# A DiT block on eight cores: late modulation tiles on POOL's DMA queue, a four-slot weight ring with raw weights in place, and another order within the values rounds

### What is the reference?

```python
def reference(x, c, ctx, c_ctx, w_ada, b_ada, w_in, ...):          # DEPTH = 1, x 512 x 2048, ctx 256 x 2048
    m  = adaln(c, w_ada[l], b_ada[l])                              # silu(c) @ w_ada + b, six vectors of 2048
    mc = adaln(c_ctx[None], w_ada[l], b_ada[l])
    qd, kd, vd, qh, zf, zb, ih, gh = split_projection(modulate(h, sh1, sc1) @ w_in[l])
    # the same projection for ctx; rotary embedding on qd and kd
    o_da = da_output(diff_attend(qd, keys, vals, lam), ...)        # 8 heads, keys and values of x and ctx
    # hgrn2: gated linear recurrence, forward and backward, started from the states of ctx
    o_hg = hg_output(o_f + flip(o_b), gh, ...)
    y = concatenate([o_da, o_hg]) @ w_out
    h = layer_norm(ALPHA * h + gt1 * y)
    u = modulate(h, sh2, sc2)
    ff = square(relu(u @ w_ff1)) @ w_ff2                           # 2048 -> 8192 -> 2048
    return layer_norm(ALPHA * h + gt2 * ff)
```

### What does the change do?

Three things are changed together. The 128 `adab` loads move from SyncE's queue to POOL's queue, each waiting only for the sum that frees its buffer. The two raw buffers of the weights are given up for a fourth ring slot: from chunk `U0` to `OUT0` a chunk is loaded into the low half of its own slot, once TensorE has used the slot's former chunk, so four chunks at most are loaded, split or in use (three in the values rounds, where a slot holds Y). In the projections the third chunk ahead is split behind the chain work (`late_splits`). From `OUT0` on the split ring has 6 slots instead of 5 and the raw ring 24 buffers instead of 26. In the values rounds the copies of Y come ahead of the chain work, the modulation of the slab ahead of both, the levels start one round earlier, and the loads of slabs and rows are issued in another order.

```diff
--- before.py
+++ after.py
@@ -51,7 +51,7 @@
 RAW_A = 2
 SLABS = 8
 XST = 4
-RING_A, RING_B = 3, 5
+RING_A, RING_U, RING_V, RING_B = 3, 4, 3, 6
 
 
 BLOCKS_OWN = 3 * KT
@@ -91,6 +91,7 @@
 
 EARLY = sum(BETWEEN[:3]) + RAW_A
 IN_PLACE = len(FIRST) - EARLY
+U0 = EARLY + IN_PLACE
 
 
 V0 = A_CHUNKS
@@ -131,8 +132,8 @@
 X_MOD, X_HI, X_LO = 4, (6, 8, 10, 12), (7, 9, 11, 13)
 
 
-INTER_STEP = 3
-LEVEL_STEP = 5
+INTER_STEP = 2
+LEVEL_STEP = 4
 HG_SPLIT = LEVEL_STEP + LEVELS + 2
 DA_STEP = KT + 1
 
@@ -200,8 +201,10 @@
     coef = sb("coef", [P, 1])
     pairs = sb("pairs", [P, 2])
     dmat = sb("dmat", [P, OWN])
-    raw = [sb(f"raw{i}", [P, CW]) for i in range(RAW_A)]
-    w2 = [sb(f"w2_{i}", [P, 2, CW], f32r) for i in range(RING_A)]
+    ring_place = cur[0]
+    w2 = [sb(f"w2_{i}", [P, 2, CW], f32r) for i in range(RING_U)]
+    wraw = [nc.alloc_sbuf_tensor_at(f"wraw{i}", [P, CW], f32, offset=ring_place + 8 * CW * i + 4 * CW) for i in range(RING_U)]
+    raw = [nc.alloc_sbuf_tensor_at(f"raw{i}", [P, CW], f32, offset=ring_place + 8 * CW * (RING_U - 1) + 4 * CW * i) for i in range(RAW_A)]
 
 
     x_place = cur[0]
@@ -279,7 +282,6 @@
     hgh = sb("hgh", [P, NT_TILES, HO], f32r)
     assert cur[0] <= own_end, (cur[0], own_end)
     dah = nc.alloc_sbuf_tensor_at("dah", [P, NT_TILES, HO], f32r, offset=x_place)
-    y2 = [w2[RING_A - 1][:, b, :].rearrange("p (h v n) -> p h v n", h=HEADS, v=2) for b in range(2)]
 
 
     cur[0] = x_place
@@ -313,7 +315,7 @@
     assert cur[0] <= da_place, (cur[0], da_place)
     xo = nc.alloc_sbuf_tensor_at("xo", [P, KT, OWN], f32, offset=diag_place + 4 * (D // 2))
     cur[0] = start_place
-    w2 += [sb(f"w2_{i}", [P, 2, CW], f32r) for i in range(RING_A, RING_B)]
+    w2 += [sb(f"w2_{i}", [P, 2, CW], f32r) for i in range(RING_U, RING_B)]
     assert cur[0] <= chain_end
 
 
@@ -323,7 +325,6 @@
     cur[0] = x_place + 2 * slab_bytes
     IN_LATE = 2 * slab_bytes // (4 * CW)
     rawb += [sb(f"rawb{i}", [P, CW]) for i in range(IN_SLABS, IN_SLABS + IN_LATE)]
-    rawb += raw
     cur[0] = work
     IN_ADA = 3
     rawb += [sb(f"rawb{i}", [P, CW]) for i in range(len(rawb), len(rawb) + IN_ADA)]
@@ -372,6 +373,7 @@
         "u_full", "u_hi", "u_ready", "skip_ready", "f1_ready", "f_full", "ff_ready", "fhi_ready", "f_ready",
         "out_ready", "out_stored")}
     raw_loaded = [nc.alloc_semaphore(f"raw_loaded{i}") for i in range(RAW_A + IN_PLACE)]
+    wraw_loaded = [nc.alloc_semaphore(f"wraw_loaded{i}") for i in range(RING_U)]
     rawb_loaded = [nc.alloc_semaphore(f"rawb_loaded{i}") for i in range(RAW_B)]
     slab_loaded = [nc.alloc_semaphore(f"slab_loaded{m}") for m in range(SLABS)]
     main_free = [S["main_free0"], S["main_free1"]]
@@ -387,9 +389,11 @@
         if EARLY <= n < EARLY + IN_PLACE:
             place = adar[(n - EARLY) // 2].rearrange("p k n -> p (k n)")
             return place[:, (n - EARLY) % 2 * CW:(n - EARLY) % 2 * CW + CW], raw_loaded[RAW_A + n - EARLY], 16
+        if n < EARLY:
+            return raw[n % RAW_A], raw_loaded[n % RAW_A], 16 * (n // RAW_A + 1)
         if n < OUT0:
-            m = n if n < EARLY else n - IN_PLACE
-            return raw[m % RAW_A], raw_loaded[m % RAW_A], 16 * (m // RAW_A + 1)
+            slot = slot_of(n)
+            return wraw[slot], wraw_loaded[slot], 16 * sum(slot_of(p) == slot for p in range(U0, n + 1))
         slot = (n - OUT0) % RAW_B
         return rawb[slot], rawb_loaded[slot], 16 * ((n - OUT0) // RAW_B + 1)
 
@@ -412,29 +416,49 @@
 
     def slot_of(n):
 
+        if n < U0:
+            return ring_at(n) % RING_A
         if n < V0:
-            return ring_at(n) % RING_A
-        return (n - V0) % 2 if n < OUT0 else (n - OUT0) % RING_B
+            turn = (n - U0) % RING_U
+            return RING_U - 1 if turn == 0 else ring_at(U0 - RING_U + turn) % RING_A
+        if n < OUT0:
+            return slot_of(V0 - RING_U + (n - V0) % RING_V)
+        turn = (n - OUT0) % RING_B
+        return slot_of(OUT0 - RING_V + turn) if turn < RING_V else Y_SLOT if turn == RING_V else turn
+
+    Y_SLOT = slot_of(V0 - 1)
+    assert sorted(slot_of(OUT0 + j) for j in range(RING_B)) == list(range(RING_B))
+    y2 = [w2[Y_SLOT][:, b, :].rearrange("p (h v n) -> p h v n", h=HEADS, v=2) for b in range(2)]
 
     def free_at(n):
 
-        if n < V0:
+        if n < U0:
             return n - RING_A + 1
+        if n < V0 + RING_V:
+            return n - RING_U + 1
         if n < OUT0:
-            return max(p for p in range(n) if slot_of(p) == slot_of(n)) + 1
+            return n - RING_V + 1
         if n < OUT0 + RING_B:
-            return OUT0 - 1 if slot_of(n) == 0 else OUT0
+            return min(n - RING_V + 1, OUT0)
         return n - RING_B + 1
 
     def ahead(n):
 
-        if n < V0:
-            return min(n + RING_A - 1, V0 - 1)
         return min(n + RING_B - 1, N_CHUNKS - 1 if n >= FF0 else FF0 - 1)
 
     def splits(n):
 
-        return range(STARTED if n == STARTED else OUT0 if n == OUT0 else ahead(n - 1) + 1, ahead(n) + 1)
+        return range(OUT0 if n == OUT0 else ahead(n - 1) + 1, ahead(n) + 1)
+
+    def split_until(n, late):
+
+        return min(n + RING_A - 1 + (late and n + RING_A >= U0), V0 - 1)
+
+    def first_splits(n):
+        return range(STARTED if n == STARTED else split_until(n - 1, True) + 1, split_until(n, False) + 1)
+
+    def late_splits(n):
+        return range(split_until(n, False) + 1, split_until(n, True) + 1)
 
     def source(n):
 
...
@@ -539,48 +561,20 @@
 
                 sp.wait_ge(S["ada0_lo"], 2 * (t - 3))
                 sp.dma_start(adar[t % 4][:, :, :], wada_early[t]).then_inc(S[f"ada0_loaded{t % 4}"], 16)
-            for n in range(EARLY, EARLY + IN_PLACE + RAW_A):
-                if n < EARLY + IN_PLACE:
-
-                    sp.wait_ge(S["ada0_lo"], HALVES - 6 + 2 * ((n - EARLY) // 2))
-                else:
-                    sp.wait_ge(S["lo_ready"], n - IN_PLACE - RAW_A + 1)
+            for n in range(EARLY, U0):
+
+                sp.wait_ge(S["ada0_lo"], HALVES - 6 + 2 * ((n - EARLY) // 2))
                 load(n)
-
-            turns = iter(range(ADA_TURNS))
-
-            def ada_load(t):
-
-                sp.dma_start(adab[t % 2][:, :], wada_late[t]).then_inc(S[f"ada_loaded{t % 2}"], 16)
-
-            def ada_next():
-
-                t = next(turns)
-                if t + 2 < ADA_TURNS:
-                    sp.wait_ge(S["ada_summed"], t + 1)
-                    ada_load(t + 2)
-
-            sp.wait_ge(S["silrow_full"], 1)
-            for t in range(2):
-                ada_load(t)
-            for n in range(STARTED, A_CHUNKS):
-                for m in splits(n):
-                    if EARLY + IN_PLACE + RAW_A <= m + RAW_A < A_CHUNKS:
-                        sp.wait_ge(S["lo_ready"], m + 1)
-                        load(m + RAW_A)
-                kind, h, c = ORDER[n]
-                if kind == "own":
-                    if ada_own(h, c):
-                        ada_next()
-                    continue
-                for e in slots_of(h, c):
-                    for _ in range(ada_turns(h, e)):
-                        ada_next()
-
-            def values_load(i):
-
-                sp.wait_ge(S["lo_ready"], V0 + i - RAW_A + 1)
-                load(V0 + i)
+            sp.wait_ge(S["lo_ready"], EARLY)
+            load(U0)
+
+            def ring_load(n):
+
+                sp.wait_ge(S["chunk_used"], free_at(n))
+                load(n)
+
+            for n in range(U0 + 1, V0 + 2):
+                ring_load(n)
 
             def slab_load(m):
 
@@ -607,32 +601,25 @@
 
             rows_load(0)
             rows_load(1)
-            values_load(0)
             for m in range(4):
                 slab_load(m)
-            values_load(1)
+            rows_load(2)
+            ring_load(V0 + 2)
             for m in range(KT):
-                if m == 12:
-                    slab_load(14)
-                    slab_load(15)
-                if m + 2 < KT:
-                    rows_load(m + 2)
-                if m + 4 < 14:
+                if m + 3 < KT:
+                    rows_load(m + 3)
+                if m + 4 < KT:
                     slab_load(m + 4)
-                values_load(m + 2)
+                ring_load(V0 + m + 3)
             for m in range(KT):
-                if m + 2 < KT:
-                    values_load(KT + m + 2)
-                for _ in range(ADA_STEPS[KT + m]):
-                    ada_next()
+                if m + 3 < KT:
+                    ring_load(V0 + KT + m + 3)
                 for i in range(IN_SLABS + IN_LATE):
                     if rawb_after(i) == m + 1:
                         sp.wait_ge(S["y_full"], KT + m + 1)
                         load(OUT0 + i)
             for n in range(OUT0 + IN_SLABS + IN_LATE, N_CHUNKS):
-                if n < OUT0 + RAW_B - IN_ADA:
-                    sp.wait_ge(S["lo_ready"], OUT0 - RAW_A + n - OUT0 - IN_SLABS - IN_LATE + 1)
-                elif n < OUT0 + RAW_B:
```

(74 more changed lines are left out.)

### What does the profiler show before the change?

The page is one execution under the profiler, slowest core; times in us unless marked ns, Lnnn a source line. Parts: engine busy times, 40 slices in busy tenths (PEclk is TensorE's granted clock), DMA queues, the critical chain, the costliest instruction groups (busy, mean ns, idle before and its releaser), DMA issues.

```text
span 1372.6 us, 14982 instructions; the slowest of 8 cores (1350.0 to 1372.6 us)
## 1 busy us (share of the span) xinstructions
PE 1135.4 (83%) x5262; PEld 872.7 (64%) x5262; DVE 1029.2 (75%) x1393; ACT 673.9 (49%) x840; POOL 72.3 (5%) x70
## 2 busy tenths in 40 slices
PE   3777889998989898989788997868498898778785
PEld 1222678877878787877677786756365665555453
DVE  4787557676867777775689867569889998778776
ACT  2776443334343434331534442246478787666772
POOL 0322300000000000000015000000100000000000
PEclk8998877879999999999889998879699999989986
DMA  9899555768777777774674589889699999999991
GB/s 281 282 332 337 182 169 168 207 196 226 210 220 231 225 226 222 228 215 141 152 153 141 124 248 292 291 286 308 190 331 330 335 331 334 332 334 329 339 331 63
DMA packets 91753, 338.82 MB, mean 247 GB/s; under 512 B 10512, under 2 KB 10976, under 8 KB 87584
## 3 DMA queue, kind: packets, MB, share of 16 engines
q1 hardware_dynamic: 88560, 329.64, 77.2%
q10 hardware_dynamic: 2720, 6.85, 1.5%
q0 software_dynamic: 400, 1.38, 0.3%
HBM read 337.27 MB, written 0.56 MB: 246 GB/s over the span
## 4 chain that ended last, share of the span: by engine, by line
PE 37%; DVE 26%; DMA 18%; issue 7%; ACT 7%; DVEq 3%; POOL 0%; SPq 0%; ACTq 0%; POOLq 0%
PE acc L742 23%; DVE w L1319 14%; DMA rawb<-wstream 10%; ACT w L1019 4%; PE sc L881 3%; DMA adab<-wada_late 3%; PE acc L941 3%; DMA xst<-xc 2%; DVE adab L1643 2%; PE qb L760 2%; PE tb L799 2%; DMA raw<-wstream 1%; DMA adar<-wada_early 1%; PE acc L896 1%; PE sc L778 1%
## 5 line engine op out<-in xcount | busy, mean ns | idle before, releaser
L742 PE MATMUL acc<-x,w 128*128 128x512 f32 (+1 forms) x1920 | 394.3, 367 | 39.7 <-DVE w L1319 39.0
L742 PEld LDWEIGHTS acc<-x,w 128*128 128x128 f32 x1920 | 329.2, 203 | 91.8 <-ACT w L1019 41.7
L1319 DVE TENSOR_TENSOR w<-rawb,w 128x1024 fp32r<-128x1024 f32 x266 | 312.1, 1220 | 51.0 <-ACT w L1019 49.7
L1019 ACT ACTIVATE w<-rawb 128x1024 fp32r<-128x1024 f32 x266 | 268.9, 1051 | 52.4 <-DMA rawb<-wstream 39.6
L1019 ACT ACTIVATE w<-raw 128x1024 fp32r<-128x1024 f32 (+1 forms) x146 | 151.6, 1050 | 263.7 <-PE acc L742 136.1
L1319 DVE TENSOR_TENSOR w<-raw,w 128x1024 fp32r<-128x1024 f32 (+1 forms) x146 | 176.1, 1214 | 114.5 <-ACT w L1019 114.3
L1643 DVE CUSTOM_DVE_ANT_0 adab<-adab,silrow 128x1024 f32<-128x1024 f32 x128 | 155.8, 1218 | 35.6 <-DMA adab<-wada_late 35.3
L986 PE MATMUL sc<-w,uhl 128*128 128x512 f32 x512 | 149.3, 432 | 25.0 <-DVE uhl L1817 9.9
L941 PE MATMUL acc<-w,fhl 128*128 128x512 f32 x512 | 143.5, 427 | 24.3 <-DVE w L1319 21.4
L986 PEld LDWEIGHTS sc<-w,uhl 128*128 128x128 f32 x512 | 96.8, 204 | 76.3 <-issue 32.7
L941 PEld LDWEIGHTS acc<-w,fhl 128*128 128x128 f32 x512 | 98.6, 203 | 62.8 <-ACT w L1019 27.7
(11 more groups left out here) (238 smaller groups left out, 1095.3 us busy)
## 6 DMA issues: line engine op xcount, KB each, us to landing
rawb<-wstream SPq DMA_DIRECT2D x266, 512.0 KB, 18.2
adab<-wada_late SPq DMA_DIRECT2D x128, 512.0 KB, 5.1
raw<-wstream SPq DMA_DIRECT2D x101, 512.0 KB, 6.1
adar<-wada_early SPq DMA_DIRECT2D x32, 1024.0 KB, 10.1
raw<-wown SPq DMA_DIRECT2D x41, 512.0 KB, 4.9
xst<-xc ACTq DMA_DIRECT2D x16, 384.0 KB, 9.1
xkf<-xt SPq DMA_DIRECT2D x14, 384.0 KB, 6.7
mrow<-rows SPq DMA_DIRECT2D x16, 256.0 KB, 6.2
```

The lines of the kernel that those rows point to most:

```text
L742: ins = pe.matmul(bank[:, lo:hi], w2[slot_of(n)][:, w, kk * P:(kk + 1) * P], x2[:, CK * j + kk, lo // OWN:hi // OWN, x, :], start=j == 0 a ...
L1019: act.activation(whi(slot)[:, 0:width(n)], buf[:, 0:width(n)], ACT.Copy).then_inc(S["hi_ready"], 1)
L1319: tt(wlo(slot)[:, 0:w], raw_of(n)[0][:, 0:w], w2[slot].bitcast(f32)[:, 0, 0:w], ALU.subtract).then_inc(S["lo_ready"], 1)
```

### How fast was the old version?

| what | us |
|---|---|
| median of the timed runs | 1373.95 (1370.1 to 1417.7) |
| the profiled execution's own time | 1374.42 |
| its span, slowest core | 1372.6 (cores 1350.0 to 1372.6) |
| PE / PEld / DVE / ACT / POOL busy | 1135.4 / 872.7 / 1029.2 / 673.9 / 72.3 |
| mean granted TensorE clock, slowest core | 0.895 |

### Did it help?

Run time went up by 1.8%.

The changed kernel takes 1396.18 us (median; 1392.76 to 1400.37) beside 1374.81 us of the kernel before in the same comparison: ratio 1.0183, 95% interval 1.0141 to 1.0225. The ratio is formed from the executions in which no die ran at a lower granted clock, so it is not the quotient of the two medians, one of which counts an execution of 1417.7 us. By the ratio the change costs 1.8%, about 25 us, clear of noise though less than 2%. The profiled execution spans 1397.2 us on its slowest core (cores 1378.9 to 1397.2; granted clock 0.894 there, 0.895 before).

What follows compares the result with a forecast made beforehand. Different limits per stage: mainly TensorE in the projections, VectorE in the first values rounds, tile and Y-half waits in later rounds, DMA engines from 1100 to 1300 us. 1374 - 15 - 11 - 7 + 1 = 1342 us, range 1316 to 1372.

Steps and rivals of the forecast that it cites:

- the third chunk split ahead: Projections: covers one more chunk per head, about 43 us of TensorE's waits for late low halves; a third taken back, 15 us.
- The forecast of the other side: Projections: load and both splits follow each slot release; two more 4 us waits per head add 64 us, whole 1420 us.
- a slower kernel: Whole kernel: slower was given a chance of 0.08, within 2% 0.39, faster by over 2% 0.53.
- The rounds, forecast 18 us shorter: Values rounds: 11 us from Y halves first and tiles on their own queue, some 7 us from earlier rows and levels.
- earlier rows and levels: Values rounds: starting rows and levels earlier was to give some 7 us more.
- Y halves first and tiles on their own queue: Values rounds: about two thirds of TensorE's 16.8 us lost to late Y halves, 11 us; VectorE's 31.1 us no further gain.
- The feed-forward part: From 1100 to 1300 us: DMA engines busy all the time at 334 GB/s, nothing lightens that, about 400 us stay.
- the smaller raw ring: Feed-forward part: two raw buffers fewer against one more slot costs a chunk or two, under 3 us.

### Why was the prediction wrong?

**The main cause.** The four-slot ring with raw weights in place put the whole time of a load in front of ScalarE's and VectorE's chain work, once per head. It made the projections 20.1 us longer (531.1 us against 511.0, medians of the cores), where the median of the whole kernel rose by 21.4 us and the profiled executions lie 25.6 us apart (median cores). With only the projections' ring put back to two raw buffers and three slots, they took 512.0 us, and the ratio of the kernel to the kernel before fell from 1.0183 to 1.0051. With the new ring kept and only the split of the second chunk ahead moved from ahead of a chunk's chain work to behind it, they took 512.3 us (ratio 1.0069). With only the tiles moved to POOL's queue, in the kernel before, they took 513.6 us. So it is not the ring alone but the ring together with a split that stands too early for it. The ring was not run with the tiles on SyncE's queue; whether it costs as much there is not shown. Of the 54 us between the forecast of 1342 us and the measured 1396 us, some 35 lie in the projections (15 us shorter forecast, 20.1 us longer measured) and some 21 in the rounds (18 us shorter, 3.5 us longer).

**The step that failed: the third chunk split ahead takes back a third of TensorE's stalls, 15 us.** This term had nothing behind it. In each engine's order, what is split behind one chunk's chain work comes directly ahead of the next chunk's chain work, and there the kernel before split the same chunk already. The traces show it: until the projections end, ScalarE, VectorE and TensorE run the same sequence of instructions in both kernels. With the third chunk's split taken out, the changed kernel has the same sequences from start to end, took 1.0189 times the time before and 529.9 us in the projections, the same as with it. The stalls were read rightly as one per head, but not what they hang on. TensorE stands still ahead of a head's sixth stripe chunk, whose split comes in ScalarE's and VectorE's order behind the gate chain, so the stall ends with the chain. What lengthened it was the start of the chain. In front of it stands the split of the fifth stripe. Before, that waited for a slot until 0.3 us after TensorE began the fourth stripe, with its data long in a raw buffer; now it waited until 4.1 us after, since the load was issued at the slot's release and was waited for over 6.34 us. The chain began 3.5 us later and the head took 3.5 us longer (66.4 us for 62.8; medians of six heads on eight cores 67.3 and 63.7 us). TensorE's idle time in six heads grew from 31.1 to 54.5 us.

The Trainium skill says in "PSUM — Partial Sum Buffer", section "Engine vs sequencer instructions", that the queues of ScalarE and VectorE are strict FIFO. The trace agrees: the copy of a map came at 457.71 us, behind the split that stood 6.34 us at its load, though the matmuls that it reads had ended at 451.8 us.

**The forecast of the other side: four chunks in flight instead of five, 64 us more in the projections.** The mechanism was named, the load following the slot's release, but it was taken to cost two more waits of 4 us per head and the whole outcome of a slower kernel was given a chance of 0.08. It cost 3.5 us in each head, once. The row that should have raised its chance was there before the change: ScalarE waited 30.7 us in 300 us at loads of own chunks, with two raw buffers to hide them. The question not asked was which split stands ahead of the chain and how long before it its slot comes free: 2.1 us (the load issued at 450.52, the fourth stripe begun at 452.61), against 6.2 us from that issue to the split.

**The rounds, forecast 18 us shorter, became 3.5 us longer** (-5.7 and +9.2 us). For the first 16 the direction was right and the size near the 7 us that were expected of earlier rows and levels: with the new order alone, on the kernel before, they took 127.9 us for 132.7. Another 11 us were to come from Y halves first and tiles on their own queue, mostly in the last 16 (12.6 of TensorE's 16.8 us of waits for low Y halves lay there), and that step failed: they took 101.6 us for 92.4. TensorE's wait for low Y halves did not shrink there, it grew from 10.5 to 13.4 us (medians of the eight cores, as all waits and landings in this paragraph): ahead of the low Y half VectorE sums a tile, and the tile was late. Moving the tiles to POOL's queue, alone, gave 97.2 us. A tile then took 7.3 us from issue to landing for 6.1 us before, and VectorE's wait for tiles rose from 23.6 to 33.5 us. With the last 22 tiles cut to 8 KB the rounds took 83.1 us, so the tiles' traffic sets the pace; but then ScalarE's wait at the loads of values weights fell too, from 15.6 to 3.4 us, and whether the tiles' lateness or their bytes cost the time is open. The other 4.4 us of the 9.2 come neither from the queue alone nor from the order alone (92.4 us). They were there with the projections' ring of before too (101.0 us). VectorE's wait for tiles is no part of them (33.4 us in the changed kernel); ScalarE's wait at the loads of values weights is 15.6 us, where it was 7.7 us with the queue alone changed. That points to the in-place loads of these rounds, but no run isolates them.

The Trainium skill, "DMA: Bandwidth & Descriptors", section "Latency and other measured facts", gives about 1 us to the first byte for a transfer issued from GpSimd and about 0.6 us from the hardware path. From issue to landing the traces show no such difference in the projections: 4.6 us from SyncE's queue before and 4.6 us from POOL's with the queue alone changed; the 5.0 us of the changed kernel came with its ring. In the busy rounds the 1.2 us between 7.3 and 6.1 us are more than the two figures differ.

**What held.** The feed-forward part stayed with the DMA engines, busy all the time at 329 GB/s (334 before); it was 5.0 us longer where under 3 us were given for the smaller raw ring. Of the other runs, those that kept the smaller ring had 392.2 to 396.4 us there, and those with the ring of before 391.3 to 393.3 us, so a few us may be its, but this was not isolated. The output projection gained 3.7 us. TensorE's clock did not make the projections longer: in the six heads the granted clock was 0.956 before and 0.930 after, but TensorE was busy as long (350.5 and 349.9 us), so the loss is idle time.

### What carries over to other kernels?

An in-order engine that splits weights and also does chain work should meet, ahead of the chain, only data whose load was issued a full load time earlier; when a raw buffer is given up for an in-place slot, every demand that stood at "slot free" moves to "slot free plus load". Look at which instruction stands in front of the chain in its engine's order before counting buffers. A stall at the end of a chain isn't shortened by work prepared behind the chain. And before a new order is given a price, write down each engine's sequence with and without it: "behind this chunk's chain" and "ahead of the next chunk's chain" can be the same place, as they were here.

### What did the runs show of the hardware that was not expected?

In the busy rounds a 512 KB tile took longer to land from POOL's queue than from SyncE's. With the queue alone changed it was 7.3 us from issue to landing in rounds 17 to 32 against 6.1 us before, though on SyncE's queue the tiles stood among the weights; the values weights, which stayed on SyncE's queue, landed in 6.6 us for 8.7 us (all medians of the eight cores). So a queue of its own did not bring the tiles sooner; it was the other transfers that came sooner. In the projections, with the DMA engines less busy, the same move changed nothing (4.6 us both times). A tile of only 8 KB still took 4.0 us in the rounds. POOL itself was busy 528 ns with each issue.
